# Three operand products of the recurrence's second direction made by GpSimd instead of VectorE

**Trace summary.** How to read it: one execution, slowest core, us unless ns; L and a number is a source line. 1 busy time by engine, 2 the same in 40 slices (tenths; PEclk the granted TensorE clock), 3 DMA queues, 4 the chain that set the end, 5 groups by cost and what they waited for, 6 DMA issues and landing times. The chain is left out here.

```text
span 7249.4 us, 108340 instructions
## 1 busy us (share of the span) xinstructions
PE 5720.1 (79%) x43754; PEld 2831.8 (39%) x43754; DVE 3867.2 (53%) x9220; ACT 1142.5 (16%) x2805; POOL 2506.5 (35%) x2672
## 2 busy tenths in 40 slices
PE   6888888997757777777978888898966577777778
PEld 4676764454421111111246766654543211111112
DVE  4454547102698777754134545471048977777541
ACT  3242421001110000000032424210011100000000
POOL 0000000000257777777600000000004677777765
PEclk9999999998779999999998999999988899999999
DMA  2000010322889999999920000012127999999997
GB/s 90 15 22 15 22 29 21 122 87 78 286 310 406 409 409 409 407 405 409 386 81 17 19 15 21 23 28 67 50 76 286 337 409 409 409 409 407 406 387 308
DMA packets 672857, 1541.11 MB, mean 213 GB/s; under 512 B 57058, under 2 KB 318840, under 8 KB 672376
## 3 DMA queue, kind: packets, MB, share of 16 engines
q0 software_dynamic: 368640, 1342.34, 47.1%
q1 hardware_dynamic: 302960, 191.46, 8.9%
q10 hardware_dynamic: 776, 0.28, 0.0%
HBM read 1530.21 MB, written 3.67 MB: 212 GB/s over the span
## 5 line engine op out<-in xcount | busy, mean ns | idle before, releaser
L2000 PE MATMUL ps<-arena,w 128*32 128x512 f32 x5120 | 2273.8, 600 | 680.6 <-DMA arena<-peer_v,arena 671.1
L1887 DVE CUSTOM_DVE_ANT_0 arena<-arena,ps 128x1024 f32<-128x1024 f32 x1280 | 1536.9, 1221 | 796.0 <-DMA arena<-peer_u,arena 767.0
L1786 POOL DMA_INDIRECT arena<-peer_u,arena x1280 | 1220.1, 953 | 818.5 <-issue 317.4
L2000 PEld LDWEIGHTS ps<-arena,w 128*32 128x32 f32 x5120 | 457.5, 109 | 2473.9 <-DMA arena<-peer_v,arena 1641.9
L451 PE MATMUL ps<-h,w 128*128 128x512 f32 x4032 | 1172.5, 451 | 257.2 <-issue 137.2
L1798 POOL DMA_INDIRECT arena<-peer_v,arena x1280 | 1219.7, 953 | 432.1 <-issue 309.5
L451 PEld LDWEIGHTS ps<-h,w 128*128 128x128 f32 x4032 | 643.7, 198 | 786.1 <-issue 676.6
L607 PE MATMUL ps<-arena 64*64 64x64 f32 (+1 forms) x21376 | 765.2, 227 | 57.4 <-ACT arena L843 26.2
L607 PEld LDWEIGHTS ps<-arena 64*64 64x64 f32 x21376 | 738.0, 134 | 68.9 <-issue 39.1
L920 POOL COPY arena<-unit 128x640 f32<-128x640 f32 x32 | 23.1, 722 | 1855.5 <-POOLq L83 1854.5
L1948 ACT ACTIVATE arena<-arena 128x4 f32<-128x4 f32 x320 | 66.1, 207 | 2747.1 <-DVEq L1892 2747.1
(11 more groups left out here) (296 smaller groups left out, 4990.1 us busy)
## 6 DMA issues: line engine op xcount, KB each, us to landing
w<-w_in SPq DMA_DIRECT2D x132, 512.0 KB, 4.0
arena<-ada_w SPq DMA_DIRECT2D x24, 2048.0 KB, 10.8
w<-peer_wq SPq DMA_DIRECT2D x64, 512.0 KB, 10.0
arena<-peer_u,arena POOLq DMA_INDIRECT x1280, 15.7
arena<-peer_v,arena POOLq DMA_INDIRECT x1280, 15.7
w<-w_a_out SPq DMA_DIRECT2D x16, 512.0 KB, 4.0
w<-w_out SPq DMA_DIRECT2D x16, 512.0 KB, 4.2
w<-w_b_out SPq DMA_DIRECT2D x16, 256.0 KB, 2.7
```

The source lines that it names most:

```text
L1786: eng.indirect_dma_start(ub[:, n % RING, :], None, ut, off).then_inc(u_in[n % RING], 16)
L1887: eng.tensor_tensor_reduce(ub[:, r, :], ub[:, r, :], token_rows[:, :], 1.0, 0.0, ALU.mult, ALU.add, hid[:, i:i + 1]).then_inc(u_free, 1)
L2000: mm = eng.matmul(sums[32 * j:32 * j + 32, c0:c0 + 512], wide[:, j, 32 * k:32 * k + 32], vb[:, r, c0:c0 + 512], start=(k == 0), stop=(k == ...
```

**Timings so far.**

| what | before |
|---|---|
| time, median of 3 runs | 7256.28 us (7254.31 to 7260.08) |
| the profiled execution's own time | 7251.25 us |
| its span in the profile | 7249.4 us |
| TensorE matmul busy (PE) | 5720.1 us, 79% |
| VectorE busy (DVE) | 3867.2 us, 53% |
| ScalarE busy (ACT) | 1142.5 us, 16% |
| GpSimd busy (POOL) | 2506.5 us, 35% |

**Task.**

```python
kk = (k * k_k).reshape(Bn, T, *hs)
kk = kk / jnp.maximum(jnp.linalg.norm(kk, axis=-1, keepdims=True), 1e-12)
k_dir = (k[:, :, None, :] * (1 + (a - 1) * k_a)).reshape(Bn, T, 2, *hs)   # a, decay: one for each direction

def step(S, inp):
    r_t, w_t, k_t, v_t, kk_t, a_t = inp
    sa = jnp.einsum('bdhvk,bdhk->bdhv', S, -kk_t)
    S = S * w_t[..., None, :] + sa[..., :, None] * (kk_t * a_t)[..., None, :] + v_t[..., :, None] * k_t[..., None, :]
    y = jnp.einsum('bdhvk,bdhk->bdhv', S, r_t)
    return S, y
```

**Modification.** GpSimd makes the second direction's `B.sig[1]`, `B.a[1]` and `B.b[1]`, in four instructions, of which the third multiplies by -1 what VectorE's `scalar_tensor_tensor` had multiplied within the product. It waits for a new semaphore, `nkk_ready`, and for all six exponentials, and signals another new one, `bd_ready_1`. VectorE makes the first direction's operands alone and goes on to the mix of v. TensorE waits for one semaphore for each direction.

```diff
@@ semaphores
+    nkk_ready, bd_ready_1 = s("key_direction_ready"), s("second_operands_ready")
@@ TensorE
                 if (what, c0) == ("b_ar", 0):
-                    eng.wait_ge(bd_ready, e_ + 1)
+                    eng.wait_ge((bd_ready, bd_ready_1)[e_], 1)
@@ GpSimd
             eng.sem_inc(plain, 2)
+            eng.wait_ge(nkk_ready, 1)
+            eng.wait_ge(exps, 6)
+            ch(eng.tensor_tensor(B.sig[1], nkk, B.rate[1], ALU.mult))
+            ch(eng.tensor_tensor(B.a[1], chunks(nkk), chunks(B.e[1]), ALU.mult))
+            ch(eng.tensor_scalar(B.sig[1], B.sig[1], -1.0, None, ALU.mult))
+            ch(eng.tensor_tensor(B.b[1], chunks(B.sig[1]), chunks(B.x3[1]), ALU.mult))
+            eng.sem_inc(bd_ready_1, 1)
@@ VectorE
-            for e_ in range(2):
-                ch(eng.tensor_tensor(B.sig[e_], nkk, B.rate[e_], ALU.mult))
-                ch(eng.tensor_tensor(B.a[e_], chunks(nkk), chunks(B.e[e_]), ALU.mult))
-                ch(eng.scalar_tensor_tensor(out=B.b[e_], in0=chunks(B.sig[e_]), scalar=-1.0, in1=chunks(B.x3[e_]),
-                                            op0=ALU.mult, op1=ALU.mult))
-                eng.sem_inc(bd_ready, 1)
+            eng.sem_inc(nkk_ready, 1)
+            ch(eng.tensor_tensor(B.sig[0], nkk, B.rate[0], ALU.mult))
+            ch(eng.tensor_tensor(B.a[0], chunks(nkk), chunks(B.e[0]), ALU.mult))
+            ch(eng.scalar_tensor_tensor(out=B.b[0], in0=chunks(B.sig[0]), scalar=-1.0, in1=chunks(B.x3[0]),
+                                        op0=ALU.mult, op1=ALU.mult))
+            eng.sem_inc(bd_ready, 1)
             mix(2, v)
```

**After the run.** The kernel now needs 0.58% more time.

| what | before | after |
|---|---|---|
| time, median of 6 runs each | 7257.52 us (7252.8 to 7260.08) | 7298.92 us (7295.52 to 7303.05) |
| ratio, 95% interval | | 1.0058 (1.0045 to 1.0071) |
| span of the profiled execution | 7249.4 us | 7297.7 us |
| mean granted clock of TensorE in it | 0.944 | 0.941 |

The changed kernel is slower by 41.4 us, on average 2.6 us in each of the 16 passes. The page after, its span, its busy times, and the groups that answer to TensorE's products and to GpSimd's first new instruction. (The columns of a group: busy us, mean ns of one, then the idle time before it and what ended most of it.)

What follows compares the result with a forecast made beforehand. TensorE was taken to bound the kernel between v's projection and the recurrence's products, waiting for ScalarE's copy. Nought gained and GpSimd's work off the path summed to 0 in each of 16 passes: 7256 us, range 7249 to 7264.

Steps and rivals of the forecast that it cites:

- TensorE waits for ScalarE's copy of v, and VectorE is 1.5 us ahead of it: Before the recurrence's products: ScalarE's copy ends at 145.30, VectorE's operands at 143.84; TensorE's wait is 1.64 us a pass.
- What VectorE gains is nobody's wait, so the gain is nought: VectorE sheds about 2.6 us and starts the mix of v at 145.30, not 146.6; gain on the path nought.
- GpSimd ends some 6.7 us before TensorE wants the second direction: GpSimd's four new instructions, started at about 141.3, end near 148; TensorE wants the second direction's b at 154.73.
- A product was put at 1.74 us: GpSimd's 640-column product, three times, estimated from its 512-column tensor-tensor of 1.39 us.
- the scaling was put at 0.72 us: GpSimd's scaling in the second direction's operands, taken to cost about as much as its 640-column copy.
- The work was forecast at 6.5 us with hand-overs: GpSimd's three products and scaling for the second direction: 5.9 us, with hand-overs some 6.5.
- The sum is 0 in each of 16 passes: Whole kernel: no gain or cost on TensorE's path in any pass, so 7256 us stays.
- Contention makes VectorE's three instructions twice as long: Strongest way to slower, first direction's operands: 2.55 us doubles, 1.0 us late, 16 us in all, 7272 us; slower 0.05.

**Why the prediction was wrong.**

The main cause: VectorE's three instructions for the first direction, 2.55 us before, took 5.3 us in the second pass (268.35 to 273.67), because GpSimd read its own operands from SBUF at the same moment and the two engines took turns. They had a slack of about 1.5 us, that is, they were ready that long before TensorE could use them. So TensorE started its products 1.5 us later in 14 passes and 1.0 us later in the first pass of each layer, 23.2 us in all, and the longer idle time brought TensorE to its lower clock (1.2 instead of 2.4 GHz) for 51 us more, worth up to 25 us. With the first direction's operands made late by repeated instructions of VectorE's own, and no work for GpSimd, both costs came too: 26.7 us of longer waits and 82 us more at the lower clock, 7322.49 us. With GpSimd's start put behind those three instructions, and nothing else changed, the kernel took 7259.68 us instead of 7298.92, beside 7256.61 before.

- TensorE waits for ScalarE's copy of v, and VectorE is 1.5 us ahead of it: right, and it gives the size of the loss. The start moved only by what went beyond the slack: 2.8 us longer, less the slack of 1.5, plus 0.2 for hand-overs.
- What VectorE gains is nobody's wait, so the gain is nought: right. With GpSimd's start put later, VectorE is free of the second direction and TensorE's waits at the products are those of before, 26.2 us.
- GpSimd ends some 6.7 us before TensorE wants the second direction: right in its result, 7.1 us in the second pass, and wrong in its parts. A product was put at 1.74 us and takes 1.32 alone, the scaling was put at 0.72 us and took 2.27; the two errors partly cancel, which is luck. The work was forecast at 6.5 us with hand-overs and took 268.34 to 276.05, 7.7 us, with GpSimd's own waits for VectorE in it.
- "The sum is 0 in each of 16 passes": this step failed; the runs showed 2.6 us in a pass, 1.45 of it as TensorE's longer wait. The sum priced the instructions that moved and gave those that stayed on VectorE their old duration, although for the first 2.55 us the new work ran at the same time as the work with the least slack of the pass.
- Contention makes VectorE's three instructions twice as long, 1.0 us a pass, 16 us in all, 7272 us: this was the strongest rival, anything slower had a chance of 0.05, and it is the mechanism that came true. Its first factor was right (5.3 against 2.55 us, 2.1 times). But 1.0 us a pass was 1.5 in most, since the three took 0.2 us more than twice their time and the hand-over to TensorE 0.2 more, and the clock was left out. Filling the longer gap with products on TensorE that nobody reads took about 26 of the 41 us away and left the operands just as late: 7272.12 us. That this is the 7272 of the rival is chance: its 16 us were all wait, and here 24 us of wait stand against some 9 that the clock gave back.

The trace of the kernel before had the price in it. In another stage GpSimd runs the very group of products that the forecast took its durations from, at times beside VectorE. The timeline of before there:

```profile
1147.98 0.35 DVE L1273 SCALAR_TENSOR_TENSOR arena<-arena,par 128x128 f32<-128x128 f32 x1
...
1148.37 0.75 DVE L1272 SCALAR_TENSOR_TENSOR arena<-arena,par 128x512 f32<-128x512 f32 x1
...
1148.71 1.53 POOL L1150 TENSOR_TENSOR arena<-arena 128x512 f32<-128x512 f32 x1 [15.50 <-ACTq L1205]
1149.16 1.24 DVE L1273 SCALAR_TENSOR_TENSOR arena<-arena,par 128x128 f32<-128x128 f32 x1
...
1150.32 0.46 POOL L1152 TENSOR_TENSOR arena<-arena 128x128 f32<-128x128 f32 x1
```

VectorE's line 1273, 0.35 us everywhere else in this stretch, takes 1.24 us beside GpSimd's product, and ends at 1150.40, 0.16 us after it. GpSimd's takes 1.53 us here; another, at 1131.41 with VectorE idle, took 1.27. The mean of 1.39 us, which the forecast used, mixed both cases. Read instance by instance, that group would have said that the two engines block each other.

The Trainium skill, SBUF — State Buffer, section Who interferes with whom, states that a VectorE instruction with two inputs in SBUF contends with a GpSimd instruction that reads SBUF, not with one that only writes it. This case's traces agree on both: 0.83 us became 1.99 beside GpSimd's products, and stayed 0.83 beside ten GpSimd fills.

What stays open is when the clock falls. With an idle time of 1.64 us before the products it never fell in the 20 us behind their start, in any of the 16 passes of the kernel before, nor in those of the kernel with GpSimd's start put later. With 2.60 us it fell at the products in one pass of two, with 3.15 to 3.17 us in 7 of 14, and with 3.31 us (VectorE made late by itself) in 13 of 16. Equal idle times had different ends, so the length of the gap alone doesn't decide it.

**What to carry to other kernels.**

Before work goes from VectorE to GpSimd, list what VectorE does in that same moment and how much slack it has: if both read two operands from SBUF, count nearly the sum of their times, not the longer one (0.83 and 1.32 us alone made 2.0 each here). Work that has 8 us to spare should start behind the instruction that has 1.5 us to spare; here the choice of one semaphore made that difference, about 39 us. And where a wait of TensorE grows, look at the granted clock behind it: here the clock cost up to as much again as the wait did, some 25 us beside 23.

**What the runs showed of the hardware.**

- With products of two SBUF operands on both, VectorE and GpSimd took turns, an instruction at a time: 640-column products of two float32 operands that take 0.83 and 1.32 us alone took 1.99 and 2.00 us beside each other. Beside GpSimd's scaling of one operand VectorE's product took 1.22 us, less than a full turn more. A VectorE product with one operand from a bank kept its 0.42 us, and beside GpSimd's fills all kept 0.82 to 0.83 us. Both engines' busy time holds the time in which they stand still, so VectorE's rose by 26 us with 48 instructions fewer.
- GpSimd's scaling by a constant, estimated at 0.72 us from its copy, took 2.27 us beside VectorE and 2.13 us when it started later, more than a product. How much of that is its own work was not measured.
- After an idle time of TensorE of 2.6 to 3.3 us its clock was at the lower level in 21 of 32 passes, and 80 small products took 1.3 to 2.9 us longer there than their 4.62. After 1.64 us, or with the gap filled, it was so in none.
